# A down projection in seven half-size products for eight, with its weight sums made in the stage before

**Profiler page.** How to read it: one execution, slowest core, us unless ns; L and a number is a source line. 1 busy time by engine, 2 the same in 40 slices (tenths; PEclk the granted TensorE clock), 3 DMA queues, 4 the chain that set the end, 5 groups by cost and what they waited for, 6 DMA issues and landing times.

```text
span 2737.4 us, 44204 instructions
## 1 busy us (share of the span) xinstructions
PE 2619.4 (96%) x15584; PEld 2544.8 (93%) x15584; DVE 2000.6 (73%) x3702; ACT 1517.8 (55%) x2983; POOL 476.3 (17%) x619
## 2 busy tenths in 40 slices
PE   8999999898899999989999999999999899999998
PEld 7999999787789989989999999999999899999997
DVE  7999998678777767799898767777676635455363
ACT  6666776576567744455555655555555524334241
POOL 1343344478412420000000000000000000000000
PEclk9999999889899999989999999999999999999999
DMA  5354344466574448856655555545655465466432
GB/s 180 114 173 160 122 164 145 131 221 224 185 259 130 142 156 289 301 185 206 227 188 186 163 180 190 165 152 165 234 168 166 136 241 190 166 215 215 168 115 95
DMA packets 232374, 493.34 MB, mean 180 GB/s; under 512 B 25588, under 2 KB 121716, under 8 KB 228068
## 3 DMA queue, kind: packets, MB, share of 16 engines
q1 hardware_dynamic: 182608, 420.23, 46.5%
q10 hardware_dynamic: 45732, 53.32, 5.9%
q0 software_dynamic: 3824, 17.07, 1.6%
HBM read 388.21 MB, written 102.33 MB: 179 GB/s over the span
## 4 chain that ended last, share of the span: by engine, by line
PE 73%; DVE 13%; DMA 5%; issue 4%; ACT 3%; POOL 1%; SPq 0%; ACTq 0%; DVEq 0%; POOLq 0%
PE bank L2430 11%; PE bank L2431 11%; PE bank L2432 11%; PE bank L2157 10%; PE bank L2158 10%; PE bank L2159 10%; PE bank L2235 5%; PE bank L2264 2%; PE bank L2247 2%; DVE w_lo L1298 2%; PE bank L2263 1%; DVE xT L1306 1%; DMA normed_rows<-x 1%; DVE d L1461 1%; DMA past<-in_past 1%
## 5 line engine op out<-in xcount | busy, mean ns | idle before, releaser
L2430 PE MATMUL bank<-b_hi,w_hi 128*128 128x348 f32 x2016 | 651.6, 323 | 21.1 <-ACT u2s L1176 10.1
L2432 PE MATMUL bank<-b_hi,w_lo 128*128 128x348 f32 x2016 | 649.3, 322 | 0.0
L2431 PE MATMUL bank<-b_lo,w_hi 128*128 128x348 f32 x2016 | 648.9, 322 | 0.0
L2430 PEld LDWEIGHTS bank<-b_hi,w_hi 128*128 128x128 f32 x2016 | 380.0, 188 | 25.4 <-DVE w_lo L1713 22.4
L2431 PEld LDWEIGHTS bank<-b_lo,w_hi 128*128 128x128 f32 x2016 | 379.8, 188 | 0.0
L2432 PEld LDWEIGHTS bank<-b_hi,w_lo 128*128 128x128 f32 x2016 | 379.6, 188 | 0.0
L2157 PE MATMUL bank<-ff_hi,w_hi 128*128 128x416 f32 x960 | 340.4, 355 | 7.3 <-DVE ff_lo L1858 7.3
L2158 PE MATMUL bank<-ff_lo,w_hi 128*128 128x416 f32 x960 | 337.1, 351 | 0.0
L2159 PE MATMUL bank<-ff_hi,w_lo 128*128 128x416 f32 x960 | 335.2, 349 | 0.0
L1207 ACT ACTIVATE w_hi<-stage 128x1024 fp32r<-128x1024 f32 x120 | 126.9, 1058 | 337.9 <-PE bank L2159 311.3
L2157 PE MATMUL bank<-h_hi,w_hi 128*128 128x416 f32 x800 | 288.4, 360 | 19.4 <-DVE h_lo L1311 19.4
(11 more groups left out here) (282 smaller groups left out, 5280.0 us busy)
## 6 DMA issues: line engine op xcount, KB each, us to landing
stage<-in_w SPq DMA_DIRECT2D x356, 512.0 KB, 3.8
s_sum<-weight_sums SPq DMA_DIRECT2D x192, 256.0 KB, 3.0
past<-in_past SPq DMA_DIRECT2D x32, 1152.0 KB, 7.2
ff_in<-gated_rows SPq DMA_DIRECT2D x15, 1664.0 KB, 10.5
weight_sums<-s_sum SPq DMA_DIRECT2D x96, 256.0 KB, 4.4
gated_rows<-ucb SPq DMA_DIRECT2D x72, 174.0 KB, 1.9
vb<-out_v SPq DMA_DIRECT2D x48, 256.0 KB, 3.3
stage<-in_w SPq DMA_DIRECT2D x48, 256.0 KB, 3.0
```

What stands on the lines that cost most here:

```text
L2430: e.matmul(out, hi, b_hi[j][:, kb], start=begins and kb == 0, stop=False, skip_group_check=True)
L2431: e.matmul(out, hi, b_lo[j][:, kb], start=False, stop=False, skip_group_check=True)
L2432: last = e.matmul(out, lo, b_hi[j][:, kb], start=False, stop=kb == KH - 1, skip_group_check=True)
```

**Starting point.**

| What | Value |
|---|---|
| Time, median of 3 runs | 2736.43 us (2734.44 to 2740.93) |
| Profiled execution | 2739.11 us, its span 2737.4 us |
| TensorE busy, share of the span | 2619.4 us, 96% |
| VectorE / ScalarE / GpSimd busy | 73% / 55% / 17% |
| Granted TensorE clock, mean of the execution | 0.975 of full speed |
| Matmuls of gate and up, recorded | 3 x 2016, of 348 columns |
| Matmuls of the down projection, recorded | 3 x 960, of 416 columns |
| DMA over the span | 180 GB/s mean |

**Reference program.**

```python
def decoder_layer(x, pos, conv_a_hist, lru_h0, ffn_hist, attend, p):
    ...
    x = x + jnp.concatenate([ya, yb], axis=-1) @ p['w_out']
    h = rmsnorm(x, p['g_ffn'])
    uf = h @ p['w_ffn_gate']
    uf_ext = jnp.concatenate([ffn_hist.astype(x.dtype), uf], axis=1)
    uc = causal_dwconv(uf_ext, p['conv_f_w'], p['conv_f_b'])
    x = x + (jax.nn.gelu(uc) * (h @ p['w_ffn_up'])) @ p['w_ffn_down']
    ...
y_prompt = rmsnorm(xp, g_final)
y_sample = rmsnorm(xs, g_final)
```

**Patch.** For each of three pairs of column halves the down projection becomes seven products i of half size (half of the outputs, half of the inner channels, 348 columns). Each product is made of 3 groups g of the inner channels times 4 output tiles d, and each such step has four times three matmuls with a weight block of 128 x 512. That is 252 steps q in all. Four of the seven moving operands are sums, made in place by GpSimd before ScalarE and VectorE split them. Four of the seven weight operands are sums too. They are made once by VectorE in twelve units of four operations during gate and up (from the second pair of it), stored to device memory, and loaded from there by all three pairs. The banks accumulate over products, and after each product VectorE adds the bank to the residual tile of the output. The squares, the mean and the scaling of the final norm go by halves of 348 columns. At the begin of gate and up, one operand of the first pair is split earlier, and the normed rows are stored in two halves for each chunk.

```diff
-FIRST = {(0, 3): T3, (0, 4): T4, (0, 6): B22}
+FIRST = {(0, 0): T3, (0, 3): T4, (0, 6): B22}
...
-FF_BEGINS = {(-1, 4): (0, range(0, KH)), (-1, 5): (0, range(KH, KD)), (0, 2): (1, range(0, KH)), (0, 4): (1, range(KH, KD))}
-DOWN_BEGINS = {(0, 0): 0, (0, 1): 1, (0, 3): 2}
...
+DOWN_BEGINS = {4: 0, 5: 1}
...
+KQ = FT // 2 // KH
+KN = KD // 2
+STEP, ROUND = KQ * KN, 7 * KQ * KN
+HALVES = PAIRS * ROUND
+SLOTS = 3
...
+def down_at(q):
+    p, off = divmod(q, ROUND)
+    i, r = divmod(off, STEP)
+    return (p, i) + divmod(r, KN)
+U_ORDER, V_ORDER = (0, 3, 5, 6), (1, 2, 4)
+TO = ((0, 0), (0, 0), (1, 1), (0, 1), (0, 1), (1, 1), (1, 0))
+SUMS = {2: 0, 3: 1, 5: 2, 6: 3}
+SUM_WEIGHT = {2: 0, 3: 1, 4: 3, 5: 2}
+D_UNITS, D_EVERY = KN * KQ, 3
...
+            def load_half(q):
+                p, i, g, d = down_at(q)
+                if q >= HSLOTS:
+                    e.wait_ge(lo_ready, N_DOWN + q - HSLOTS + 1)
+                if i in SUM_WEIGHT:
+                    src = a["sd"][d, g, SUM_WEIGHT[i]]
+                else:
+                    src = down_half(d + KN if i == 6 else d, g if i == 0 else KQ + g)
+                loaded, _ = half_loaded(q)
+                e.dma_start(raw_half(q), src).then_inc(loaded, 16)
...
-            def store_h(c):
-                e.wait_ge(h_normed, KD * (c + 1))
-                e.dma_start(a["h"][:, :, cols(c)], x1[c % 2][:]).then_inc(h_stored, 16)
+            def store_h(c, half_):
+                ks = slice(KH * half_, KH * half_ + KH)
+                e.wait_ge(h_normed, KD * c + KH * half_ + KH)
+                e.dma_start(a["h"][:, ks, cols(c)], x1[c % 2][:, ks]).then_inc(h_stored if half_ else h_half_stored, 16)
...
+            def split_group(x):
+                p, r = divmod(x, 7 * KQ)
+                i, g = divmod(r, KQ)
+                if x < SLOTS:
+                    e.wait_ge(tile_done, finished(MACROS - 1, (0, 1, 3)[x]))
                 else:
+                    e.wait_ge(tile_done, N_DOWN + KN * (x - SLOTS) + KN)
+                if i == 0:
+                    e.wait_ge(b11_loaded[g], X0 + 16 * p + 16)
+                elif i == 1:
+                    e.wait_ge(b21_loaded, R0 + 48 * p + 48)
+                elif i == 4:
+                    e.wait_ge(b22_loaded, R0 + 48 * p + 48)
+                else:
+                    e.wait_ge(summed_t, d_sum(p, SUMS[i], g))
+                e.activation(b_hi[d_slot(x)][:], d_raw_operand(i, g), ACT.Copy).then_inc(mh_ready, 1)
+            def split_down(q):
+                loaded, count = half_loaded(q)
+                e.wait_ge(loaded, count)
+                e.wait_ge(tile_done, N_DOWN + q - HSLOTS + 1)
+                e.activation(half(w_hi, q), raw_half(q), ACT.Copy).then_inc(hi_ready, 1)
...
+            def sum_d(w, j):
+                a11, a12, a21, a22, s1 = d_raw
+                if j == 0:
+                    e.wait_ge(d_loaded, D0 + 64 * w + 64)
+                    if w:
+                        e.wait_ge(d_stored, D0 + 64 * w)
+                    e.tensor_tensor(s1[:], a21[:], a22[:], ALU.add).then_inc(summed_d, 1)
+                if j == 1:
+                    e.wait_ge(summed_d, SD0 + 4 * w + 1)
+                    e.tensor_tensor(a22[:], s1[:], a11[:], ALU.subtract).then_inc(summed_d, 1)
+                if j == 2:
+                    e.wait_ge(summed_d, SD0 + 4 * w + 1)
+                    e.tensor_tensor(a21[:], a11[:], a21[:], ALU.subtract).then_inc(summed_d, 1)
+                if j == 3:
+                    e.wait_ge(summed_d, SD0 + 4 * w + 2)
+                    e.tensor_tensor(a12[:], a12[:], a22[:], ALU.subtract).then_inc(summed_d, 1)
...
+            def add_down(q):
+                p, i, g, d = down_at(q)
+                lower, h = TO[i]
+                n = d + KN * lower
+                x = res[p % 2][n][:, HALF * h:HALF * h + HALF]
+                if i == 0 and d == 0:
+                    e.wait_ge(top_loaded, X0 + 64 * p + 64)
+                if i == 2 and d == 0:
+                    e.wait_ge(low_loaded, LOW0 + 64 * p + 64)
+                e.wait_ge(tile_done, N_DOWN + q + 1)
+                if (p, i, d) != (0, 0, 0):
+                    e.wait_ge(out_added, added(p, i, d) - 1)
+                e.tensor_tensor(x, bank[d if i in U_ORDER else KN + d][:, 0:HALF], x, ALU.add).then_inc(out_added, 1)
...
+            def sum_group(x):
+                p, r = divmod(x, 7 * KQ)
+                i, g = divmod(r, KQ)
+                if i not in SUMS:
+                    return
+                first = 7 * KQ * p
+                if i == 2:
+                    e.wait_ge(ml_ready, d_split(first + g))
+                    e.wait_ge(b12_loaded, R0 + 48 * p + 48)
+                    to, plus, minus = part(0, g), part(2, g), part(0, g)
+                elif i == 3:
+                    e.wait_ge(ml_ready, d_split(first + 2 * KQ + g))
+                    e.wait_ge(b22_loaded, R0 + 48 * p + 48)
+                    to, plus, minus = part(0, g), part(3, g), part(0, g)
+                elif i == 5:
+                    e.wait_ge(summed_t, d_sum(p, 0, g))
+                    to, plus, minus = part(2, g), part(3, g), part(2, g)
+                else:
+                    e.wait_ge(ml_ready, d_split(first + KQ + g))
+                    e.wait_ge(summed_t, d_sum(p, 1, g))
+                    to, plus, minus = part(1, g), part(1, g), part(0, g)
+                e.tensor_tensor(to, plus, minus, ALU.subtract).then_inc(summed_t, 1)
+            for x in range(HALVES // KN):
+                sum_group(x)
...
-            for c in range(CHUNKS):
-                for s in range(W_DOWN):
-                    d, g, n = s // 3, s % 3, W_DOWN * c + s
-                    e.wait_ge(lo_ready, N_DOWN + n + 1)
-                    if d == 0:
-                        e.wait_ge(ml_ready, ff_split(c, KD * g + KD - 1))
-                    if g == 0:
-                        e.wait_ge(evacuated[d % 4], EV_DOWN + (KD * c + d) // 4)
-                    if n == 0:
-                        e.wait_ge(dve_a, gated(MACROS - 2))
-                    if n == 9:
-                        e.wait_ge(dve_a, gated(MACROS - 1))
-                    for k in range(KD):
-                        last = product(bank[d % 4][:, 0:C], n % RING, k, ff_hi[g][:, k], ff_lo[g][:, k],
-                                       g == 0 and k == 0, g == 2 and k == KD - 1)
-                    last.then_inc(tile_done, 1)
-                    if c and s == 2:
-                        mean_square_c(CHUNKS + c - 1, ssd)
-            mean_square_c(2 * CHUNKS - 1, ssd)
...
+            for q in range(HALVES):
+                p, i, g, d = down_at(q)
+                x, u_bank, begins = q // KN, i in U_ORDER, i in (0, 1, 2)
+                out = bank[d if u_bank else KN + d][:, 0:HALF]
+                e.wait_ge(lo_ready, N_DOWN + q + 1)
+                if d == 0:
+                    e.wait_ge(ml_ready, d_split(x))
+                if g == 0:
+                    order = U_ORDER if u_bank else V_ORDER
+                    at = order.index(i)
+                    if at:
+                        e.wait_ge(out_added, added(p, order[at - 1], d))
+                    elif p:
+                        e.wait_ge(out_added, added(p - 1, order[-1], d))
+                if q == 0:
+                    e.wait_ge(dve_a, gated(MACROS - 2))
+                if q == 2:
+                    e.wait_ge(c12_done, MACROS - 1)
+                if q == 3:
+                    e.wait_ge(dve_a, gated(MACROS - 1))
+                if q == STEP:
+                    e.wait_ge(c12_done, MACROS)
+                if i == 1 and g == 0 and d == 0 and p:
+                    e.wait_ge(frms_ready, CHUNKS + 2 * p)
+                j = d_slot(x)
+                for kb in range(KH):
+                    hi, lo = half(w_hi, q)[:, kb], half(w_lo, q)[:, kb]
+                    e.matmul(out, hi, b_hi[j][:, kb], start=begins and g == 0 and kb == 0, stop=False, skip_group_check=True)
+                    e.matmul(out, hi, b_lo[j][:, kb], start=False, stop=False, skip_group_check=True)
+                    last = e.matmul(out, lo, b_hi[j][:, kb], start=False, stop=g == KQ - 1 and kb == KH - 1, skip_group_check=True)
+                last.then_inc(tile_done, 1)
```

More of the change, by code:

```diff
@@ L451, in b_split, with d_split, d_slot, d_sum @@
             return KD * CHUNKS + 7 * p + (B11, B21, T1, T2, T3, T4, B22).index(j) + 1
-        def ff_split(c, k):
-            return KD * CHUNKS + 7 * PAIRS + FT * c + k + 1
+        def d_split(x):
+            return KD * CHUNKS + 7 * PAIRS + x + 1
+        def d_slot(x):
+            return (B11, B21, T1)[x % SLOTS]
+        def d_sum(p, j, g):
+            return 4 * PAIRS + 4 * KQ * p + KQ * j + g + 1
+        def added(p, i, d):
+            return EV_DOWN + 7 * KN * p + KN * i + d + 1
+        def part(j, g):
+            return R[j][:, KH * g:KH * g + KH]
+        def ff_complete(e, macros):
+            for u in range(2):
```

(245 more changed lines are left out.)

163 lines of the change are left out of this document (84 added, 79 removed).

**After the run.** The kernel now needs 0.9% less time.

The kernel takes 2711.65 us after the change (median of 4 runs, 2706.34 to 2713.17) and 2735.43 us before it in the same comparison. The ratio is 0.991, with a 95% interval of 0.9893 to 0.9926: faster, by 24 us, where 61 us were forecast. The profiled execution has a span of 2709.9 us, against 2737.4 us before.

What follows compares the result with a forecast made beforehand. TensorE was taken as the bound, busy 200 of 200 us in both stages. From 2736.4 us, minus 61.8 for matmuls, minus 3 for waits regained, plus 3 for new waits, came 2674.6, predicted as 2675 us, range 2664 to 2692.

Steps and rivals of the forecast that it cites:

- Fewer columns to multiply: Down projection: 3,024 matmuls of 348 columns (481.1 us) replace 2,880 of 416 (542.9 us), removing 61.8 us from the path.
- GpSimd beside the path: Down projection: GpSimd's 36 sums, 5.1 us each at most, stay beside the path, three fitting into a product's 23 us.
- The forecast's other side: Down projection: VectorE, slowed by GpSimd to 2.2 us per step, makes the kernel about 2,745 us; chance of slower 0.05.
- An allowance of 3 us for new waits: Down projection: 3 us added to the forecast time for new waits.
- VectorE's own work in a step: Down projection: VectorE needs some 1.5 of the 1.91 us of a twelve-matmul step, with splits six steps ahead.
- Weight sums in gate and up cost nothing: Gate and up: 48 weight sums take 33 us of VectorE time, where it was busy 143 of 200 us.
- Three us back at the begin of gate and up: Begin of gate and up: of waits of 6.9 and 4.5 us, some 3 us come back.
- Nothing back at the begin of the down projection: Begin of the down projection: nothing back of the 7.3 us wait, as gate and up's last blocks finish between new splits.

**Why the prediction was right about the way and wrong about the size.**

The forecast was 2675 us, 2664 to 2692; measured were 2711.65 us. The direction was right and the size was not.

**The main cause of the measured outcome.** Seven half-size products take 70 us off the down projection when nothing disturbs them, and GpSimd's sums take 44 of these back by holding VectorE. From first to last matmul the stage took 554.5 us before, 528.2 us with the change, and 484.3 us with the change and the same 36 sums made by VectorE. That kernel as a whole took 2669.3 us. With the sums nearly left out it took 2669.9 us.

**Fewer columns to multiply: right.** The forecast counted 3,024 matmuls of 348 columns at 159.1 ns, 481.1 us, for 2,880 of 416 columns at 188.5 ns, 542.9 us. With nothing in the way the new ones took 484.3 us. The old stage was in truth 554.5 us long, as it also held waits of 7.3 us at its begin and matmuls at a lower clock behind them. The pure rate had left that out, so the saving was 70.2 us for 61.8, and the 8.4 us hide a part of the miss below.

**GpSimd beside the path: the step that failed.** The forecast said that what is added should stay beside the path, because GpSimd's sums "would take 5.1 us each even at its slowest shown rate" and "three of them fit into the 23 us of a product". A sum took 3.58 us, so GpSimd had time enough. (The rate was not the slowest of the trace before, which has one of 1.85 us for 416 columns; nothing hung on it.) The step priced the sums on the engine that makes them, not what they do to the other one. While a sum ran, VectorE instructions with both operands in SBUF did not get through: of 38 that began in that time, 36 ended only after the sum, and weight splits of 0.69 us lasted up to 3.7 us. Each sum cost VectorE 2.6 us, against 1.6 us when VectorE made it itself. Handing this work over took away more VectorE time than it spared.

The forecast's other side was this very mechanism ("VectorE, slowed while GpSimd adds, falls behind"), but at a constant rate of 2.2 us for a step, and so as unlikely. On average VectorE would keep up even so: 437.9 us for 252 steps are 1.74 us, below TensorE's 1.91. The holds hurt because they come in bursts. Seven sums ran in a row, 24.66 us, while VectorE got through seven instructions, six short ones and one long split. Its lead of six steps, 11.5 us, was used up, and TensorE waited 4.75 us and then 1.24 us in each pair. With these sums started 7 to 8 us apart, and nothing else changed, VectorE was busy for nearly as long (430.3 us), but the stage took 497.2 us and the kernel 2685.3 us. An allowance of 3 us for new waits stood in the sum where 27.5 us were found (23.4 for weight splits, 0.5 for additions to the output, and 3.6 more for the sums of squares than the 4.3 us that remain when VectorE makes the sums). The other 16.4 of the 43.9 us are, by subtraction, matmuls at a lower clock: behind the wait of 4.75 us they started 0.29 us apart instead of 0.16, and over the stage the granted clock was 0.96, where it was 1.00 with the sums on VectorE. The trace bears out most of it: 116 matmuls of the stage started over 0.24 us behind the one before, waits not counted, where it was 10 with the sums on VectorE, and 106 times 0.13 us are 14 us.

The Trainium skill, "SBUF — State Buffer", section "Who interferes with whom", states that a VectorE instruction with two SBUF inputs contends with a GpSimd instruction that reads SBUF, and that one with at most one SBUF input, outside the two-port modes, does not. The trace agrees on both sides: the 84 additions that read one operand from a bank never took longer than 0.522 us, the three that began beside a running sum included, while splits, sums of squares and final scalings (at least two SBUF operands each) reached 3.5 us and more.

**VectorE's own work in a step: right.** An estimate of 1.5 of 1.91 us was made. With GpSimd's sums nearly left out, VectorE was busy 343.3 us, or 1.36 us for a step.

**Weight sums in gate and up cost nothing: right, as far as tested.** With three quarters of these additions nearly left out, their loads and stores in place, the kernel took 2709.4 us, not distinguishable from 2711.7, and gate and up 996.3 us for 996.6.

**Three us back at the begin of gate and up: right there, lost elsewhere.** The two waits at the begin shrank from 6.9 and 4.5 to 5.2 and 3.0 us, which is 3.2 us. But waits for a VectorE addition (`upb`) inside gate and up grew from 6.5 to 11.3 us, also to 10.4 us in the kernel with the sums on VectorE. With the weight sums made small they were 11.0 us, so these additions are not the cause; what is was not isolated. The stage's own length, 996.6 us for 992.9, says less: with the same code for gate and up it took 993.7 us when VectorE made the moving sums and 992.8 us when they were nearly left out.

**Nothing back at the begin of the down projection: near in size, by luck.** The old waits of 7.3 us went, and three GpSimd sums in a row, 11.4 us, put one of 5.2 us in their place. With the sums on VectorE there was none.

**What to carry to other kernels.**

Price work given to GpSimd on VectorE too: while it reads SBUF, count a VectorE instruction with two SBUF operands as held until GpSimd's ends, and compare the total with what the work costs on VectorE itself (here 2.6 us for each sum against 1.6). A lead of some steps absorbs one hold and not a burst, so look at the longest row of such instructions, not at the average; if they must be on GpSimd, space them. The profile of a kernel before such a change can hint at it: a weight split of 128 x 1,024 took 1,364 ns on average in the early stages, where GpSimd worked, and 1,226 ns in the old down projection, where it rested (that GpSimd is the cause of this difference was not tested).

**What the runs showed of the hardware.**

GpSimd and VectorE took turns where both wanted two SBUF operands: in each row of seven sums, 24.66 us long, one VectorE instruction got through for each sum. So the held instruction was not starved, but its length became that of GpSimd's. A sum took as long in a row (24.66 / 7 = 3.52 us) as by itself (3.58 us at 2217.30). In two cases out of 38 it was the other way: the split that began while a sum ran took its usual 0.70 us, and the sum 4.18 us.

A short wait costs twice. After 4.75 us without a matmul the next ones started 0.29 us apart instead of 0.16, and the 20 us stretch around it held 63 matmuls for 127: 64 missing ones are 10.2 us at 0.159 us each, for waits of 6.0 us.
